# Writing out the experts of a two-layer encoder, and turning the next rows inside the last trip

## The edit

The eight experts of the first pass are written out one by one in TensorE's program; the loop remains for further passes. The tests of the width ask for 128, 136 and 144 in turn and then halve what is left. The seventh trip of an expert is written apart from the loop of six, and holds the turning of the next rows. ACT, DVE and the loads queue the tiles gu0 to gu2 of the next trip at the end of a trip. The input load is cut in four, the constants in two; the norm of the second layer writes to another buffer, and the spill is issued later.

```diff
-        sp.dma_start(X[:], x_dram).then_inc(sem("x_in"), 16)
-        sp.dma_start(cst[:], a["consts"]).then_inc(sem("consts_in"), 16)
+        for i in range(NT):
+            sp.dma_start(X[:, i, :], x_dram[:, i, :]).then_inc(sem(f"x_in{i}"), 16)
+        sp.dma_start(cst[:, 0:P], a["consts"][:, 0:P]).then_inc(sem("ident_in"), 16)
+        sp.dma_start(chunk_w[:, 0, :], chunk_src(0, 0)).then_inc(chunk_full[0], 16)
...
+        sp.dma_start(cst[:, P:CW], a["consts"][:, P:CW]).then_inc(sem("consts_in"), 16)
...
-                sp.dma_start(spill_v, X[:]).then_inc(sem("spilled"), 16)
...
+                if l and c == 0:
+                    sp.dma_start(spill_v, X[:]).then_inc(sem("spilled"), 16)
...
+            pe.wait_ge(sem("eact_split"), turn * (4 * GT) + (k + 1))
...
+                    if q == s == 0 and results_of is not None:
+                        ins.then_inc(sem("y_turned"), 4)
...
# wide trip, between the two down tiles
+                if g == 0:
...
+                    if last:
+                        for k in range(4):
+                            rows_turned(turn + 1, k)
...
# narrow trip
+            turn_act(3)
+            if last:
+                for k in range(3):
+                    rows_turned(turn + 1, k)
+            down(2)
+            down(3)
+            if last:
+                rows_turned(turn + 1, 3, results_of=turn)
...
-            with pe.If(n > p * CAP + widths[0]):
-                by_width(n, p, products, widths[1:])
+            low = 1 if widths[0] <= P + 16 else len(widths) // 2
+            with pe.If(n <= p * CAP + widths[low - 1]):
+                by_width(n, p, products, widths[:low])
             with pe.Else():
-                products(widths[0])
+                by_width(n, p, products, widths[low:])
...
+            counts = [pe.value_load(n_int[0:1, e + 1:e + 2], min_val=0, max_val=T) for e in range(NE)]
             pe.sem_inc(sem("pe_ready"), 1)
-            with pe.Fori(0, PASSES) as p:
+            for e in range(NE):
+                by_width(counts[e], 0, lambda width: expert(e, width))
+            with pe.Fori(1, PASSES) as p:
...
# ACT, end of a trip and of an expert
+                    trip(turn, i)
+                    next_high(load + 1, 0)
+                    act_high(load, 3)
+                    next_high(load + 1, 1)
+                    next_high(load + 1, 2)
...
+                    next_high(load + 1, 0)
+                    act_high(load, 3)
+                    rows_scaled(turn + 1)
+                    next_high(load + 1, 1)
+                    next_high(load + 1, 2)
+                results(turn)
...
# DVE
-            if w == "m" and l:
-                dve.wait_ge(sem("spilled"), 16)
...
+                x_low(turn + 1)
+                if not last:
+                    gu_low_of(load + 1, 1)
+                    gu_low_of(load + 1, 2)
...
-            norm(l, "m", X, X)
+            norm(l, "m", X, XN if l else X)
```

More of the change, by code:

```diff
@@ L530, in _ @@
     def _(sp):
-        sp.dma_start(X[:], x_dram).then_inc(sem("x_in"), 16)
-        sp.dma_start(cst[:], a["consts"]).then_inc(sem("consts_in"), 16)
+        for i in range(NT):
+            sp.dma_start(X[:, i, :], x_dram[:, i, :]).then_inc(sem(f"x_in{i}"), 16)
+        sp.dma_start(cst[:, 0:P], a["consts"][:, 0:P]).then_inc(sem("ident_in"), 16)
+        sp.dma_start(chunk_w[:, 0, :], chunk_src(0, 0)).then_inc(chunk_full[0], 16)
         sp.dma_start(par[:], a["params"]).then_inc(sem("par_in"), 16)
-        for c in range(3):
+        for c in range(1, 3):
             sp.dma_start(chunk_w[:, c, :], chunk_src(0, c)).then_inc(chunk_full[c], 16)
+        sp.dma_start(cst[:, P:CW], a["consts"][:, P:CW]).then_inc(sem("consts_in"), 16)
         sp.dma_start(M[0:32, 0:640], a["onehot"]).then_inc(sem("rel_in"), 16)
@@ L619, in _, with load_gu, load_d, expert_loads @@
         if stop == "end":
-            sp.dma_start(gu_w[:, 0, :], a["moe_gu"][0]).then_inc(gu_full[0], 16)
-            def expert_loads(turn, e):
-                with sp.Fori(0, GT) as i:
-                    load = turn * GT + i
[L626 to L634, removed]
+            def load_gu(load, e, i, j):
+                sp.wait_ge(sem("eact_ready"), load * 4 + (j + 1))
+                sp.dma_start(gu_w[:, j, :], a["moe_gu"][e, 4 * i + j]).then_inc(gu_full[j], 16)
+            def load_d(load, e, i):
+                for g in range(2):
+                    sp.wait_ge(sem("d_done"), load * 2 + (g + 1))
+                    sp.dma_start(d_w[:, g, :].rearrange("p (f w) -> p f w", f=2),
+                                 a["moe_d"][e, bass.ds(4 * i + 2 * g, 2)].rearrange("f p w -> p f w")).then_inc(d_full[g], 16)
+            def expert_loads(turn, e, last):
+                with sp.Fori(0, GT - 1) as i:
+                    load = turn * GT + i
+                    load_gu(load, e, i, 3)
+                    load_d(load, e, i)
+                    for j in range(3):
+                        load_gu(load + 1, e, i + 1, j)
+                load = turn * GT + (GT - 1)
+                load_gu(load, e, GT - 1, 3)
+                load_d(load, e, GT - 1)
                 sp.wait_ge(sem("x_scattered"), 16 * 2 * NT)
@@ L638, in expert_loads, with pass_loads @@
                     sp.dma_start(xrow[0:n, s, :], moe_in[bass.ds((turn + 1) * CAP + lo, n), :]).then_inc(sem("x_row"), 16)
-            with sp.Fori(0, NE) as e:
-                expert_loads(e, e)
+                if not last:
+                    for j in range(3):
+                        load_gu(load + 1, e + 1, 0, j)
+            def pass_loads(p):
+                for j in range(3):
+                    load_gu(p * (NE * GT), 0, 0, j)
+                with sp.Fori(0, NE - 1) as e:
+                    expert_loads(p * NE + e, e, False)
+                expert_loads(p * NE + (NE - 1), NE - 1, True)
+            pass_loads(0)
             sp.dma_start(gfin, a["g_final"]).then_inc(sem("gfin_in"), 16)
@@ L646, in _ @@
                 with sp.If(n_max > p * CAP):
-                    with sp.Fori(0, NE) as e:
-                        expert_loads(p * NE + e, e)
+                    pass_loads(p)
             for i in range(NT):
@@ L825, in project @@
             if l == 0:
+                pe.wait_ge(sem("consts_in"), 16)
                 setup()
@@ L1133, in first_rows, with rows_turned @@
                 done(ins, u)
-        def rows_turned(turn):
+        def rows_turned(turn, k, results_of=None):
             pe.wait_ge(sem("x_row"), turn * 32)
[L1138 to L1146, removed]
@@ L1148, in wide_expert @@
-        def wide_expert(turn, width):
[L1150 to L1177, removed]
@@ L1179, in narrow_expert @@
-        def narrow_expert(turn):
-            def gate_up(load, i, j):
+            pe.wait_ge(sem("eact_split"), turn * (4 * GT) + (k + 1))
+            bank = ps[k]
+            for q in range(2):
+                for s, (lo, n) in enumerate(SLOTS):
+                    d = 2 * k + q
+                    ins = nc.tensor.transpose(bank[:, 256 * q + lo:256 * q + lo + n], xrow[0:n, s, d * P:(d + 1) * P],
+                                              ident[0:n, 0:n])
+                    if q == s == 0 and results_of is not None:
+                        ins.then_inc(sem("y_turned"), 4)
@@ new lines, in rows_turned, with wide_trip @@
+            done(ins, moe_x_use(turn, k))
+        def wide_trip(turn, i, width, last):
+            load = turn * GT + i
+            for j in range(4):
+                pe.wait_ge(sem("w_split"), nth_split(load, f"gu{j}"))
+                pe.wait_ge(sem("eact_split"), load * 4 + (j + 1))
+                w = gu_w[:, j, :].rearrange("p (s k c) -> p s k c", s=2, k=KD)
+                for s in range(2):
+                    for k in range(KD):
+                        ins = mm(ps[j][:, 256 * s:256 * s + width], w[:, s, k, :], xet[:, k, 0:width],
+                                 start=(k == 0), stop=(k == KD - 1))
+                done(ins, moe_tile_use(turn, i, j))
+                if j:
+                    pe.wait_ge(sem("eact_ready"), load * 4 + (4 + j))
+                    pe.sem_inc(sem("eact_turned"), 1)
+            for g in range(2):
+                pe.wait_ge(sem("w_split"), nth_split(load, f"d{g}"))
+                if g == 0:
+                    pe.wait_ge(sem("y_clear"), turn * 4 + 4)
+                w = d_w[:, g, :].rearrange("p (f c) -> p f c", f=2)
+                for f in range(2):
+                    pe.wait_ge(sem("eact_ready"), load * 4 + (4 + 2 * g + f + 1))
+                    for d in range(KD):
+                        ins = mm(ps[4 + d // 2][:, 256 * (d % 2):256 * (d % 2) + width], w[:, f, d * P:(d + 1) * P],
+                                 actb[:, 2 * g + f, 0:width], start=False, stop=True, skip_group_check=True)
+                ins.then_inc(sem("d_done"), 1)
+                if g == 0:
+                    pe.wait_ge(sem("eact_ready"), load * 4 + 8)
+                    pe.sem_inc(sem("eact_turned"), 1)
```

(228 more changed lines are left out.)

## What the kernel has to compute

```python
for l in range(DEPTH):
    h = rmsnorm(x, norm_mix[l])
    proj = (h @ w_in[l]).astype(f32)
    ...
    x = x + mix @ w_out[l]
    h = rmsnorm(x, norm_ffn[l])
    if l % 2 == 0:
        x = x + swiglu(h, ffn_w_gate[l // 2], ffn_w_up[l // 2], ffn_w_down[l // 2])
    else:
        x = x + moe_swiglu(h, moe_router[l // 2], ...)

# moe_swiglu, for the rows xb that chose expert e
logits = (hf @ w_router).astype(f32)
top_logit, top_e = lax.top_k(logits, TOP_K)           # TOP_K = 2, 8 experts
top_w = jax.nn.softmax(top_logit, axis=-1)
(jax.nn.silu(xb @ w_gate[e]) * (xb @ w_up[e])) @ w_down[e]   # 1024 -> 3584 -> 1024
```

## Where the time went without the edit

| what | value |
|---|---|
| median of 3 runs | 2507.9 us (2506.66 to 2515.24) |
| the profiled execution's own time | 2513.61 us |
| its span in the profile | 2511.8 us |
| mean granted clock | 0.963 |
| PE busy | 2316.5 us (92%) |
| DVE busy | 1563.2 us (62%) |
| ACT busy | 1147.1 us (46%) |
| experts' stage, first matmul of rows to last turned rows | 1184.6 us to 2475.0 us |
| input load at the start | 7.72 us, from 0.74 us |
| one copy of a bank by DVE for the results | 583 ns |
| scaling of half a bank by ACT | 450 ns |
| one split tile: ACT, then DVE | 1.9 us, 2.29 us |

### One profiled run, no edit

The page is one execution under the profiler, slowest core; times in us unless marked ns, Lnnn a source line. Parts: engine busy times, 40 slices in busy tenths (PEclk is TensorE's granted clock), DMA queues, the critical chain, the costliest instruction groups (busy, mean ns, idle before and its releaser), DMA issues.

```text
span 2511.8 us, 37876 instructions
## 1 busy us (share of the span) xinstructions
PE 2316.5 (92%) x13936; PEld 1999.9 (80%) x13937; DVE 1563.2 (62%) x1916; ACT 1147.1 (46%) x1495; POOL 248.7 (10%) x152
## 2 busy tenths in 40 slices
PE   7999989999998999988998997999898999989894
PEld 5777645888887777744898997999788998988893
DVE  3486564444442395564786664454787768888786
ACT  3422233122213432232675553434676557777774
POOL 2544100000002454200000000000000000000001
PEclk9999999999999999999999998999999999999997
DMA  5215593222203212003897784555797888989896
GB/s 179 87 42 207 175 321 141 98 86 85 100 17 101 87 57 84 35 1 116 304 352 262 268 278 161 190 199 206 266 355 281 284 292 306 354 309 351 315 350 229
DMA packets 89740, 497.75 MB, mean 198 GB/s; under 512 B 8960, under 2 KB 9104, under 8 KB 56752
## 3 DMA queue, kind: packets, MB, share of 16 engines
q1 hardware_dynamic: 85440, 481.47, 53.5%
q0 software_dynamic: 2304, 8.39, 0.9%
q10 hardware_dynamic: 1920, 6.82, 0.8%
HBM read 480.13 MB, written 51.45 MB: 212 GB/s over the span
## 4 chain that ended last, share of the span: by engine, by line
issue 53%; PE 36%; DVE 7%; DMA 2%; POOL 2%; ACT 1%; POOLq 0%; DVEq 0%; ACTq 0%
PE ps L691 7%; PE ps L692 7%; PE ps L693 7%; PE ps L1039 4%; PE ps L906 3%; PE ps L889 2%; DVE MIX L1818 1%; PE ps L997 1%; PE ps L677 1%; DMA X<-in_x 1%; POOL M L1734 1%; DVE M L2117 0%; POOL X L1738 0%; PE ps L742 0%; PE ps L986 0%
## 5 line engine op out<-in xcount | busy, mean ns | idle before, releaser
L2176 DVE TENSOR_TENSOR GUR<-REG,GUR 128x2048 fp32r<-128x2048 f32 x246 | 560.3, 2290 | 156.7 <-ACT GUR L1588 145.8
L1588 ACT ACTIVATE GUR<-REG 128x2048 fp32r<-128x2048 f32 x224 | 428.2, 1915 | 110.0 <-PE ps L1172 77.9
L1158 PE MATMUL ps<-M,REG 128*128 128x144 f32 (+2 forms) x2688 | 375.7, 303 | 29.3 <-issue 29.3
L1158 PEld LDWEIGHTS ps<-M,REG 128*128 128x128 f32 x2688 | 372.9, 193 | 30.1 <-issue 30.1
L1623 ACT ACTIVATE REG<-ps 128x208 f32<-128x208 f32 x224 | 77.1, 344 | 329.1 <-PE ps L1158 196.4
L1190 PE MATMUL ps<-GUR,HTL 128*128 128x256 f32 x1680 | 215.8, 289 | 10.9 <-DVE GUR L2176 10.9
L1190 PEld LDWEIGHTS ps<-GUR,HTL 128*128 128x128 f32 x1680 | 210.5, 196 | 11.7 <-issue 11.7
L1207 PE MATMUL ps<-GUR,HTL 128*128 128x512 f32 x840 | 206.0, 399 | 0.0
L2176 DVE TENSOR_TENSOR DR<-REG,DR 128x2048 fp32r<-128x2048 f32 x67 | 153.5, 2291 | 58.4 <-ACT DR L1588 58.4
L1172 PE MATMUL ps<-M,REG 128*128 128x144 f32 (+2 forms) x1344 | 186.0, 299 | 0.0
L1172 PEld LDWEIGHTS ps<-M,REG 128*128 128x128 f32 x1344 | 183.7, 190 | 0.0
(11 more groups left out here) (322 smaller groups left out, 3673.3 us busy)
## 6 DMA issues: line engine op xcount, KB each, us to landing
REG<-in_moe_gu SPq DMA_DIRECT2D x225, 1024.0 KB, 4.9
REG<-in_moe_d SPq DMA_DIRECT2D x112, 1024.0 KB, 7.3
REG<-in_w_in SPq DMA_DIRECT2D x50, 512.0 KB, 3.9
REG<-in_ffn_gu SPq DMA_DIRECT2D x22, 1024.0 KB, 5.1
moe_in<-in_zeros SPq DMA_DIRECT2D x25, 832.0 KB, 23.7
moe_out<-in_zeros SPq DMA_DIRECT2D x16, 832.0 KB, 55.6
REG<-in_ffn_d SPq DMA_DIRECT2D x11, 1024.0 KB, 4.9
REG<-in_w_out SPq DMA_DIRECT2D x4, 2048.0 KB, 10.3
```

What stands on the lines that cost most here:

```text
L1158: ins = mm(ps[j][:, 256 * s:256 * s + width], w[:, s, k, :], xet[:, k, 0:width], start=(k == 0), stop=(k == KD - 1))
L1588: fn(dst[:, 0, :], src, ACT.Copy).then_inc(sem("w_high"), 1)
L2176: return v.tensor_tensor(dst, src, high.bitcast(F32), ALU.subtract)
```

## Timing with the edit

The kernel now needs 0.67% more time.

The change made the kernel slower: 2528.22 us, median of 6 runs (2526.49 to 2530.05), against 2511.57 us for the kernel before, timed beside it. The ratio is 1.0067, with a 95% interval of 1.0050 to 1.0084. The forecast was 2465 us.

What follows compares the result with a forecast made beforehand. TensorE was taken as the limit, its idle time between experts the time to win. Expert waits 31, clock 5 and norm chains 7 us sum to 43 us saved, forecast 2465 us, range 2448 to 2488.

Steps and rivals of the forecast that it cites:

- The tests were to cost half: Waits at width tests ahead of experts about halve: 5 us for each of two wide, 4.5 third, 7 narrow behind 200-wide.
- The eightfold code is reached by few jumps: TensorE's program for the experts: the code written out eight times is reached by few jumps; no cost booked.
- The way that I named for a slower end: Written-out experts and separate last trips fetched cold in sixteen places, mostly at 12.61 us each: 2530 us; slower 0.04.
- Turning the next rows inside the seventh trip: Expert boundaries: ACT scales three of four banks behind down products, about 2.3 us stays; 8.5 us for three last experts.
- The norm chains: TensorE's waits for normalised rows: input in four parts saves about 4 us, spill out of the way about 3.
- The clock: Matmul groups after gaps run at a lower clock, 4.63 us in place of 3.04; 5 us expected back.

## Review

### Why the prediction was wrong

**The main cause.** The kernel got slower, from 2511.6 to 2528.2 us, because the new order of the width tests puts the body of a width between one test and the next, so that each test that a wide expert fails is a jump to code that TensorE must first fetch. With the nested tests put back alone the kernel took 2506.9 us; with four more failed tests for one expert, 2545.4 us, 4.66 us a test. Ahead of the 200-wide expert, with five failed tests, TensorE idled 28.79 us, where it had idled 12.61 us. In each case the instruction queue moved two packets more or fewer for each jump: 98 with the four added, 90 in the changed kernel, 80 with the nested tests, which by the source make five jumps fewer.

**The tests were to cost half: this step failed, and it decides the sign.** I took the waits without a releaser for the price of passing tests, and reckoned that fewer tests, halved, would halve the waits, and I booked 14.5 us for the three wide experts and 7 us for the narrow one behind the widest. The narrow one did wait less, 3.74 us in place of 10.09, as a narrow expert now fails no test and its body comes first. The three wide ones waited 54.5 us in place of 29.3 us: 25.1 us lost where 14.5 us were to be won. The kernel before passed ten tests for the 200-wide expert and jumped once; the changed one passes six and jumps five times. Counting tests gave the wrong sign; counting jumps gives the right one. The trace of the kernel before held a sign of it: from 1510 to 1525 us, around the 12.61 us wait, the instruction queue moved 5 packets. The Trainium skill, on the page "Runtime: NRT & Kernel Launch", section "Instruction fetch mechanics", says that a taken branch to a target outside the pages held stalls until that page is fetched, and that pages are of 16 KiB. This case's trace agrees: the idle stretch of 28.79 us holds bursts 4.8 us apart on the instruction queue, and the run's 90 packets carry 1.47 MB, some 16 KB each. Which pages TensorE held at a jump no run here shows, and a jump can cost less: with the loop over the experts put back and the new tests kept, the 136-wide expert, which fails one test, began its first products with waits of 1.35, 0.82 and 0.95 us, none of them without a releaser.

**"The eightfold code is reached by few jumps."** This was half right. Writing the experts out was itself harmless: it moved the time by 2.1 us down with the nested tests and by 0.6 us up with the new ones, both within the uncertainty. The same section of the Trainium skill gives these stalls as a reason to unroll in full; here the unrolled experts kept their tests, and with them the stalls. The way that I named for a slower end, cold code fetched in sixteen places, 2530 us, came out near the measured number by luck: the loss came in the main from failed tests, which also cost 18.6 us with the loop in place.

**Turning the next rows inside the seventh trip.** I expected ScalarE's scaling to be hidden but for some 2.3 of 2.79 us, and the wait for a split tile to fall from 3.7 to about 1 us, in all 8.5 us for the last three narrow experts. This step was about right: their waits fell by 7.4 us (5.02, 6.55 and 6.26 us before, 2.33, 3.52 and 4.62 us after). With TensorE's old tests and loop, a narrow expert behind a narrow one took 133.6 us in place of 136.9 us without the turning inside the trip, and 132.8 us with it, so most came from the tiles, as reckoned. What I put at nothing is the price of this step behind wide experts. With TensorE's old tests and loop, and with the seventh trip in the loop and the rows turned behind it, the ratio to the kernel before is 0.9942 (0.9925 to 0.9958); with the trip apart and the turning in it 0.9983 (0.9962 to 1.0004). That is some 10 us, but the size is loose, as the times of the second run lie in two groups 10 us apart. The waits of the experts behind the three wide ones were 12.52, 8.96 and 1.11 us without, 16.39, 14.14 and 9.22 us with it, these in an execution of 2517.7 us where the median is 2509.0. No run tells the separate code from the place of the turning. Besides, the turning of a wide expert's results lost its cover: it waited 0.71 us for VectorE's first copy, and 2.18 us once the row transposes no longer stood between. That the rest of those waits is again code being fetched is likely (the run with the trip apart moved 68 packets of instructions, the one without 54), but it is read from counts and was not tested by itself.

**The norm chains.** Mechanism and size were right. I expected 4 us from the input in four parts and 3 us from the spill out of the way. TensorE's first transposes begin at 10.0 us in place of 14.7, and its wait for the norm of the second layer is 5.8 us in place of 9.3: 4.7 and 3.5 us. At the experts' first rows 6.5 us of it was left (1183.4 to 1177.0 us).

**The clock.** I expected 5 us back from shorter gaps. TensorE's gaps in all grew by 10 us, the mean granted clock fell from 0.963 to 0.957, and the same matmuls were busy for 5.0 us longer (2316.5 to 2321.5 us). The link that I used, a gap and then a slower group, held (the group of 4.63 us in place of 3.04 had a granted clock of 0.62); the gaps went the other way.

**The account.** By the two profiles, about: the three wide experts waited 25.1 us longer, the turning of their results 4.4 us, the first narrow expert 1.3 us, and the matmuls were busy 5.0 us longer; the narrow expert behind the widest waited 6.4 us less, the last three 7.4 us, and the experts began 6.5 us earlier. That makes +15.5 us, and the span grew by 15.0 us (2511.8 to 2526.8). By the ratios of the runs to the kernel before, the start, norms and other engines' order alone stand at 0.9942, with the trip apart and the turning in it at 0.9983, with the experts written out too at 0.9969, with the new tests too at 1.0067: steps of -14.6, +10.3, -3.5 and +24.6 us. The third step is smaller than the intervals, the second is loose as said, and the first ratio was timed apart from the rest.

### What to carry to other kernels

Where an engine's program branches on data, count the jumps taken on the path that runs, not the tests: let tests stand together and fall through, and put the bodies behind them. A loop's last trip written apart, with work moved into it, can cost more than it hides, so time it by itself. And read the DMA queue of instructions beside any wait that has no releaser.

### What the runs showed of the hardware

- A jump over a body of code ahead of the 200-wide expert cost TensorE 4.66 us and two packets of some 16 KB on the instruction queue, with the DMA engines otherwise idle; more jumps add up one after another (28.79 us with five failed tests, 47.43 us with nine).
- Not every jump costs that: with the loop over the experts in place, an expert that fails one test had no wait without a releaser ahead of it (the longest of its three was 1.35 us), where written out it waited 9.70 us.
- Nine tests in a row that fall through, and a tenth that jumps, are cheap: the 200-wide expert waited 9.03 us behind them, and that wait holds the jump out of the expert before it too.
- A stretch of 32 us with 28.79 us of idle time had a mean granted clock of 0.59; the next 23 us of dense products ran at 0.91, then 1.00.
